# Layer norms: inverse root by logarithm and exponential on ACT in place of square root and reciprocal

## The chip, the cores and the metric

One core of one Trainium2 chip. The metric is the device time in microseconds of one execution of the whole program, median of the runs. The engines are named as in the profile: PE is TensorE, DVE VectorE, ACT ScalarE, POOL GpSimd, SP SyncE; a queue of an engine has a q behind its name.

## The reference

The program computes one encoder layer for 256 prompt tokens and 1024 sample tokens of width 1024: half a SwiGLU, a token mixer (gated linear attention and RWKV-7 side by side), cross-attention into 256 memory tokens each, half a SwiGLU. Each of the four sublayers ends in a layer norm, and the memory tokens go through one more:

```
def _layer_norm(x, g, b, eps=LN_EPS):
    xf = x.astype(jnp.float32)
    mu = jnp.mean(xf, axis=-1, keepdims=True)
    var = jnp.mean(jnp.square(xf - mu), axis=-1, keepdims=True)
    return ((xf - mu) * lax.rsqrt(var + eps) * g + b).astype(x.dtype)

def layer(x, mem, l):
    x = _layer_norm(alpha * x + 0.5 * _swiglu(x, ...), ln_ffn1_g[l], ln_ffn1_b[l])
    tm = _token_mix(x, ...)
    x = _layer_norm(alpha * x + tm, ln_mix_g[l], ln_mix_b[l])
    ca = _memory_attn(x, mem, ...)
    x = _layer_norm(alpha * x + ca, ln_ca_g[l], ln_ca_b[l])
    x = _layer_norm(alpha * x + 0.5 * _swiglu(x, ...), ln_ffn2_g[l], ln_ffn2_b[l])
    return x
```

## The kernel before

All 1280 tokens lie side by side; a tensor of tokens has the model width on 128 partitions in eight blocks (KT) and the tokens along the free dimension. The program is a row of phases. Each opens a block in which every engine has its own list of instructions, written out by hand, and the engines wait for each other by semaphores; at the end of a phase all engines meet. Nothing is reordered: an engine works its list in the order of the code.

`norm_phase` (L443 on) is called five times: ln1 (after the first SwiGLU), memln (the memory tokens, 512 of them, so two tiles), ln2 (after the token mixer's output), ln3 (after attention; it also multiplies the result for the next residual, L511) and ln4 (the end; it writes the output to memory tile by tile and makes no split copies). The other four end in a high part (L549, a cast on ACT) and a low part (L508, on DVE) for the next phase's matmuls. A phase goes over tiles of 256 tokens (NT), five of them except in memln, with two buffers for the squares, the inverse roots and the sums in PSUM. For a tile:

- PE sums the eight blocks with a matrix of 1/1024 (L470), so that the mean stands on every partition.
- DVE subtracts the mean (`centre`, L491).
- ACT squares the centred tile (`square`, L531), eight blocks in one instruction.
- PE sums the squares in the same way (L481): the variance group, 16 matmul instructions in the trace.
- ACT takes the square root of variance plus epsilon out of PSUM (L538), DVE its reciprocal (L496).
- DVE scales the tile (L499). Gain and bias follow: blocks 4 to 7 on DVE (L503), blocks 0 to 3 on ACT (L543).
- ACT casts the high part (L549), DVE subtracts it for the low part (L508).

The order on ACT is: root of tile s, square of tile s+1, affine of tile s, cast of tile s. The order on DVE is: centre of tile s+1, reciprocal, scaling and affine of tile s, low part of tile s-1. PE makes the mean of tile s+1 before the variance of tile s.

ACT's functions come from tables that are loaded by an instruction of their own (ACT_TABLE_LOAD), which is not in the source: the compiler puts it ahead of an activation whose function is not in the table loaded before. It has the line number of that activation. In the mixin phase (L1204, L1206) the program has a logarithm that is followed by an exponential with a factor of -0.5; a tanh stands at L1173 and the softmax's exponential at L1966.

Of the kernel before, what the change touches and what calls it, by code (L numbers as in the profile page):

```python
# [15 lines left out]
ACT = mybir.ActivationFunctionType  # L16
# [421 lines left out]
def norm_phase(nc, tag, acc, ones, vecs, gain, bias, tokens=T, scale=1.0, xh=None, xl=None, after=1.0, out_d=None, weights=None):  # L438

    steps = tokens // NT
    with ExitStack() as ctx:  # L443
        m = Memory(nc, ctx, tag)
        squares = m.sb("squares", [P, 2, KT, NT])
        rstd = m.sb("rstd", [P, 2, NT])
        eps = m.sb("eps", [P, 1])
        ps = m.psum()
        mean_done, centred, squared, var_done = m.sem("mean_done"), m.sem("centred"), m.sem("squared"), m.sem("var_done")
        rooted, rstd_done, scaled, affine_a, affine_v = m.sem("rooted"), m.sem("rstd_done"), m.sem("scaled"), m.sem("affine_a"), m.sem("affine_v")  # L450
        high, low, const_set, stored = m.sem("high"), m.sem("low"), m.sem("const_set"), m.sem("stored")
        HALF = KT // 2
        block = ctx.enter_context(nc.Block())

        def tok(s):
            return slice(s * NT, (s + 1) * NT)

        def mean_ps(s):
            return ps[:, s % 2 * BANK:s % 2 * BANK + NT]

        def var_ps(s):
            return ps[:, (2 + s % 2) * BANK:(2 + s % 2) * BANK + NT]

        @block.tensor
        def _(pe):
            def mean(s):
                if s >= 2:
                    pe.wait_ge(centred, s - 1)
                for k in range(KT):
                    mm = nc.tensor.matmul(mean_ps(s), ones[:], acc[:, k, tok(s)], start=(k == 0), stop=(k == KT - 1))  # L470
                mm.then_inc(mean_done, 1)

            mean(0)
            for s in range(steps):
                if s + 1 < steps:
                    mean(s + 1)
                pe.wait_ge(squared, s + 1)
                if s >= 2:
                    pe.wait_ge(rooted, s - 1)
                for k in range(KT):  # L480
                    mm = nc.tensor.matmul(var_ps(s), ones[:], squares[:, s % 2, k, :], start=(k == 0), stop=(k == KT - 1))  # L481
                mm.then_inc(var_done, 1)

        @block.vector
        def _(dve):

            nc.vector.memset(eps[:], LN_EPS / scale ** 2).then_inc(const_set, 1)

            def centre(s):
                dve.wait_ge(mean_done, s + 1)  # L490
                nc.vector.tensor_tensor(acc[:, :, tok(s)], acc[:, :, tok(s)],  # L491
                                        mean_ps(s).unsqueeze(1).broadcast_to([P, KT, NT]), ALU.subtract).then_inc(centred, 1)

            def normalise(s):
                dve.wait_ge(rooted, s + 1)
                nc.vector.reciprocal(rstd[:, s % 2, :], rstd[:, s % 2, :]).then_inc(rstd_done, 1)  # L496
                dve.wait_ge(rstd_done, s + 1)
                dve.wait_ge(squared, s + 1)
                nc.vector.tensor_tensor(acc[:, :, tok(s)], acc[:, :, tok(s)],  # L499
                                        rstd[:, s % 2, :].unsqueeze(1).broadcast_to([P, KT, NT]), ALU.mult).then_inc(scaled, 1)  # L500
                dve.wait_ge(scaled, s + 1)
                for k in range(HALF, KT):
                    nc.vector.tensor_scalar(acc[:, k, tok(s)], acc[:, k, tok(s)], vecs[:, gain + k:gain + k + 1],  # L503
                                            vecs[:, bias + k:bias + k + 1], ALU.mult, ALU.add).then_inc(affine_v, 1)

            def finish(s):
                dve.wait_ge(high, s + 1)
                nc.vector.tensor_tensor(xl[:, :, tok(s)], acc[:, :, tok(s)], xh[:, :, tok(s)], ALU.subtract).then_inc(low, 1)  # L508
                if after != 1.0:
                    dve.wait_ge(low, s + 1)  # L510
                    nc.vector.tensor_scalar(acc[:, :, tok(s)], acc[:, :, tok(s)], after, None, ALU.mult)  # L511

            centre(0)
            for s in range(steps):
                if s + 1 < steps:
                    centre(s + 1)
                normalise(s)
                if s >= 1 and out_d is None:
                    finish(s - 1)
            if out_d is None:  # L520
                finish(steps - 1)

        @block.scalar
        def _(act):
            act.wait_ge(const_set, 1)

            def square(s):
                act.wait_ge(centred, s + 1)  # L528
                if s >= 2:
                    act.wait_ge(var_done, s - 1)  # L530
                nc.scalar.activation(squares[:, s % 2], acc[:, :, tok(s)], ACT.Square).then_inc(squared, 1)  # L531

            square(0)
            for s in range(steps):
                act.wait_ge(var_done, s + 1)
                if s >= 2:
                    act.wait_ge(scaled, s - 1)
                nc.scalar.activation(rstd[:, s % 2, :], var_ps(s), ACT.Sqrt, bias=eps[:]).then_inc(rooted, 1)  # L538
                if s + 1 < steps:
                    square(s + 1)  # L540
                act.wait_ge(scaled, s + 1)
                for k in range(HALF):
                    nc.scalar.activation(acc[:, k, tok(s)], acc[:, k, tok(s)], ACT.Identity,  # L543
                                         bias=vecs[:, bias + k:bias + k + 1],
                                         scale=vecs[:, gain + k:gain + k + 1]).then_inc(affine_a, 1)
                if out_d is None:
                    act.wait_ge(affine_v, HALF * (s + 1))
                    act.wait_ge(affine_a, HALF * (s + 1))
                    nc.scalar.copy(xh[:, :, tok(s)], acc[:, :, tok(s)]).then_inc(high, 1)  # L549

        if out_d is None:
            @block.sync
            def _(sp):
                weights.start(sp)
        else:
            @block.sync
            def _(sp):
                for s in range(steps):
                    sp.wait_ge(affine_a, HALF * (s + 1))
                    sp.wait_ge(affine_v, HALF * (s + 1))  # L560
                    sp.dma_start(out_d[:, :, tok(s)], acc[:, :, tok(s)]).then_inc(stored, 16)
                sp.wait_ge(stored, 16 * steps)
# [1449 lines left out]
def memory_phases(nc, a, vecs, kv_d, mem, ones):  # L2012

    with ExitStack() as ctx:
        m = Memory(nc, ctx, "mem")
        mh, ml = m.sb("h", [P, KT, MEM_T], F32R), m.sb("l", [P, KT, MEM_T], F32R)
        weights = LinearWeights(nc, ctx, "kv", a["ca_w_kv"])
        norm_phase(nc, "memln", mem, ones, vecs, VEC["mem_ln_g"], VEC["mem_ln_b"], tokens=MEM_T, xh=mh, xl=ml, weights=weights)
        linear_phase(nc, "kv", weights, 2 * KT, mh, ml, ((0, MEM_T),), "store", kv_d)
# [21 lines left out]
def build(nc, a, out_d):  # L2041
# [5 lines left out]
    with ExitStack() as ctx:  # L2047
# [5 lines left out]
        with ExitStack() as parts:  # L2053
            mp = Memory(nc, parts, "x1")
            xh, xl = mp.sb("xh", [P, KT, T], F32R), mp.sb("xl", [P, KT, T], F32R)
            with ExitStack() as hold:
                weights = FfnWeights(nc, hold, "ffn1", a["ffn1_w_in"], a["ffn1_w_out"])
                load_phase(nc, a["x"], a["vecs"], acc, xh, xl, vecs, weights)
                ffn_phase(nc, "ffn1", weights, xh, xl, acc)
            weights = LinearWeights(nc, parts, "mixin", a["mix_w_in"])  # L2060
            norm_phase(nc, "ln1", acc, mean_ones, vecs, VEC["ln_ffn1_g"], VEC["ln_ffn1_b"], scale=0.5, xh=xh, xl=xl, weights=weights)
            mixin_phase(nc, weights, a, xh, xl, acc[:], resid_d, proj_d, pack_d, vecs, side_d[0], side_d[1])
# [135 lines left out]
```

## Time and profile before

| | |
|---|---|
| median of 3 runs | 4022.18 us (4020.4 to 4022.59) |
| the profiled execution | 4018.0 us, span 4015.9 us |
| busy, share of the span | PE 89%, PEld 76%, DVE 47%, ACT 23%, POOL 6% |
| ACT | 907.2 us busy, 1305 instructions |
| DVE | 1877.7 us busy, 2717 instructions |
| reciprocals L496 | 22, 38.5 us |
| roots L538 | 22, 10.3 us |
| table loads | 34, of 1283 ns each |

The span goes from the first to the last instruction that the trace holds. A share of busy time is an average over all phases. For a phase whose engines take turns, the timeline of each engine tells more: it lists the instructions by start and length, with the idle time before each and what ended it, in brackets; where there is no bracket the engine went on at once.

### The profile page before, as it was taken

The page shows a single profiled execution, that of the slowest core. Times are in us where ns is not written, and L with a number is a line of the kernel's source. Part 1 is how long each engine was busy: PE and PEld are TensorE (multiplying, and loading weights), DVE is VectorE, ACT ScalarE, POOL GpSimd, SP SyncE. Part 2 cuts the span into 40 slices and gives each one's busy share as a digit, 9 for nine tenths or more (in the row PEclk, how much of TensorE's full clock was granted, in tenths as well). Part 3 has the DMA queues.
Part 4 walks back from the last instruction along what each step waited for, and adds up shares of the span by engine and source line. Part 5 has one row for each costly group of instructions (what it writes and reads, how often), then busy time and mean ns, then how long its engine had stood idle before and what let it go on. Part 6 is the DMA issues. An engine that isn't in the chain of part 4 may idle for free. (4 is left out here: it accounts for less than half of the span.)

```text
span 4015.9 us, 68299 instructions
## 1 busy us (share of the span) xinstructions
PE 3581.0 (89%) x28536; PEld 3056.6 (76%) x28536; DVE 1877.7 (47%) x2717; ACT 907.2 (23%) x1305; POOL 225.8 (6%) x348
## 2 busy tenths in 40 slices
PE   6999999998899972789999579788879999999997
PEld 5888888887677852788988368677767888888885
DVE  4544445445466017655655421503154454444546
ACT  2111111112333124533322430313131111111112
POOL 0000000000000004422221100000000000000000
PEclk9999999999899986989989789898989999999999
DMA  2100101000254320032221240010101001010001
GB/s 111 47 31 31 47 31 43 36 21 11 100 138 130 119 115 0 26 113 77 96 77 45 89 156 24 27 49 10 42 16 58 31 32 46 31 47 31 31 21 53
DMA packets 66873, 225.08 MB, mean 56 GB/s; under 512 B 4608, under 2 KB 30592, under 8 KB 60416
## 3 DMA queue, kind: packets, MB, share of 16 engines
q1 hardware_dynamic: 62656, 210.28, 15.3%
q10 hardware_dynamic: 4032, 12.06, 0.8%
q8 instruction: 149, 2.44, 0.3%
q14 instruction: 36, 0.29, 0.0%
HBM read 175.45 MB, written 46.87 MB: 55 GB/s over the span
## 5 line engine op out<-in xcount | busy, mean ns | idle before, releaser
L293 DVE TENSOR_TENSOR main_acc<-main_acc,ffn_psum 128x512 f32<-128x512 f32 (+1 forms) x1056 | 617.6, 598 | 854.5 <-PE ffn_psum L216 853.9
L205 PE MATMUL ffn_psum<-x_xh,ffn_wi_h 128*128 128x512 f32 (+1 forms) x2112 | 525.1, 357 | 49.3 <-DVE ffn_wi_l L282 49.3
L205 PE MATMUL ffn_psum<-x_xh,ffn_wi_l 128*128 128x512 f32 (+1 forms) x2112 | 525.0, 357 | 0.0
L205 PE MATMUL ffn_psum<-x_xl,ffn_wi_h 128*128 128x512 f32 (+1 forms) x2112 | 525.0, 357 | 0.0
L205 PEld LDWEIGHTS ffn_psum<-x_xh,ffn_wi_h 128*128 128x128 f32 x2112 | 372.5, 188 | 117.3 <-DVE ffn_wi_l L282 49.7
L205 PEld LDWEIGHTS ffn_psum<-x_xh,ffn_wi_l 128*128 128x128 f32 x2112 | 349.8, 188 | 60.6
L205 PEld LDWEIGHTS ffn_psum<-x_xl,ffn_wi_h 128*128 128x128 f32 x2112 | 349.3, 188 | 61.2
L216 PE MATMUL ffn_psum<-ffn_hid_h,ffn_wo_h 128*128 128x512 f32 (+1 forms) x1056 | 380.9, 361 | 12.7 <-DVE ffn_hid_l L301 10.0
L216 PE MATMUL ffn_psum<-ffn_hid_h,ffn_wo_l 128*128 128x512 f32 (+1 forms) x1056 | 378.3, 358 | 0.0
L216 PE MATMUL ffn_psum<-ffn_hid_l,ffn_wo_h 128*128 128x512 f32 (+1 forms) x1056 | 377.2, 357 | 0.0
L257 ACT CAST ffn_hid_h<-ffn_hid 128x1280 fp32r<-128x1280 f32 x44 | 55.7, 1266 | 1090.6 <-DVE ffn_hid L299 1090.6
L216 PEld LDWEIGHTS ffn_psum<-ffn_hid_h,ffn_wo_h 128*128 128x128 f32 x1056 | 199.2, 189 | 62.6 <-DVE main_acc L293 12.0
L216 PEld LDWEIGHTS ffn_psum<-ffn_hid_h,ffn_wo_l 128*128 128x128 f32 x1056 | 199.3, 189 | 31.7
L216 PEld LDWEIGHTS ffn_psum<-ffn_hid_l,ffn_wo_h 128*128 128x128 f32 x1056 | 199.6, 189 | 16.7
L1101 PE MATMUL mixin_psum<-x_xh,mixin_w_h 128*128 128x512 f32 (+1 forms) x648 | 186.0, 395 | 15.2 <-DVE mixin_w_l L1236 15.2
L253 ACT ACTIVATE ffn_hid<-ffn_psum 128x1280 f32<-128x1280 f32 x44 | 54.6, 1242 | 494.9 <-PE ffn_psum L205 494.9
L1101 PE MATMUL mixin_psum<-x_xl,mixin_w_h 128*128 128x512 f32 (+1 forms) x648 | 162.0, 358 | 0.0
L1101 PE MATMUL mixin_psum<-x_xh,mixin_w_l 128*128 128x512 f32 (+1 forms) x648 | 161.8, 358 | 0.0
L1101 PEld LDWEIGHTS mixin_psum<-x_xh,mixin_w_h 128*128 128x128 f32 x648 | 113.2, 189 | 55.8 <-issue 23.0
L1482 PE MATMUL rws_psum<-rws_br,rws_n_t 64*64 64x64 f32 x3200 | 135.2, 220 | 5.2 <-DVE rws_n_t L1681 1.0
L1619 ACT COPY rws_br<-rws_psum 128x256 f32<-128x256 f32 x200 | 75.1, 376 | 269.3 <-DVE rws_n_sb L1679 266.9
L1482 PEld LDWEIGHTS rws_psum<-rws_br,rws_n_t 64*64 64x64 f32 x3200 | 124.6, 134 | 14.6 <-ACT rws_br L1619 6.2
(303 smaller groups left out, 5493.2 us busy)
## 6 DMA issues: line engine op xcount, KB each, us to landing
ffn_w_raw_in<-ffn_w_in_dram SPq DMA_DIRECT2D x44, 1024.0 KB, 5.9
rws_pack<-pack SPq DMA_DIRECT2D x40, 900.0 KB, 6.3
ffn_w_raw_out<-ffn_w_out_dram SPq DMA_DIRECT2D x44, 512.0 KB, 3.7
mixin_w_raw<-mix_w_in_dram SPq DMA_DIRECT2D x27, 512.0 KB, 3.6
pack<-mixin_pack SPq DMA_DIRECT2D x4, 2580.0 KB, 15.2
kv_w_raw<-ca_w_kv_dram SPq DMA_DIRECT2D x16, 512.0 KB, 3.6
pack<-mixin_pack SPq DMA_DIRECT2D x4, 1920.0 KB, 12.3
proj<-mixin_low ACTq DMA_DIRECT2D x12, 640.0 KB, 3.0
```

The costliest lines, as they stand in the source:

```text
L205: mm = nc.tensor.matmul(ps[:, at + c * BANK:at + c * BANK + tn], w[:, slot, cols], x[:, k, t0:t0 + tn], start=(k == 0 and j == 0), stop=(k ...
L216: mm = nc.tensor.matmul(ps[:, at:at + tn], w[:, slot, o * P:(o + 1) * P], h[:, t0:t0 + tn], start=(j == 0), stop=(j == 2))
L253: nc.scalar.activation(hid[:], ps[:, gate_at:gate_at + T], ACT.Silu).then_inc(silu_done, 1)
L257: nc.scalar.copy(hid_h[:], hid[:]).then_inc(hid_high, 1)
L293: nc.vector.tensor_tensor(acc[:, o, t0:t0 + tn], acc[:, o, t0:t0 + tn], ps[:, at:at + tn], ALU.add).then_inc(added, 1)
L1101: mm = nc.tensor.matmul(slot(n)[:, t0:t0 + tn], w[:, n % 2, k * P:(k + 1) * P], x[:, k, t0:t0 + tn], start=(k == 0 and j == 0), stop=(k == ...
L1482: mm = nc.tensor.matmul(left(RL[d])[own(s), q], n_t[d][own(s), q], now_r[own(s), q], start=False, stop=True, skip_group_check=True)
L1619: nc.scalar.copy(br[d][m % 2][:, :, 0], left(RL[d])).then_inc(r_set[d], 1)
```

## The change

In `norm_phase` the square root becomes a logarithm of the same input with the same bias, and a second activation in place follows it, the exponential with the factor -0.5, which gives the inverse root. The semaphore `rooted` now counts the exponentials; `rstd_done`, which ordered DVE's reciprocal and its scaling, is gone with the reciprocal, and `logged` takes its place between the two activations. All five norms use it.

```
--- before.py
+++ after.py
@@ -447,7 +447,7 @@
         eps = m.sb("eps", [P, 1])
         ps = m.psum()
         mean_done, centred, squared, var_done = m.sem("mean_done"), m.sem("centred"), m.sem("squared"), m.sem("var_done")
-        rooted, rstd_done, scaled, affine_a, affine_v = m.sem("rooted"), m.sem("rstd_done"), m.sem("scaled"), m.sem("affine_a"), m.sem("affine_v")
+        rooted, logged, scaled, affine_a, affine_v = m.sem("rooted"), m.sem("logged"), m.sem("scaled"), m.sem("affine_a"), m.sem("affine_v")
         high, low, const_set, stored = m.sem("high"), m.sem("low"), m.sem("const_set"), m.sem("stored")
         HALF = KT // 2
         block = ctx.enter_context(nc.Block())
@@ -493,8 +493,6 @@
 
             def normalise(s):
                 dve.wait_ge(rooted, s + 1)
-                nc.vector.reciprocal(rstd[:, s % 2, :], rstd[:, s % 2, :]).then_inc(rstd_done, 1)
-                dve.wait_ge(rstd_done, s + 1)
                 dve.wait_ge(squared, s + 1)
                 nc.vector.tensor_tensor(acc[:, :, tok(s)], acc[:, :, tok(s)],
                                         rstd[:, s % 2, :].unsqueeze(1).broadcast_to([P, KT, NT]), ALU.mult).then_inc(scaled, 1)
@@ -535,7 +533,9 @@
                 act.wait_ge(var_done, s + 1)
                 if s >= 2:
                     act.wait_ge(scaled, s - 1)
-                nc.scalar.activation(rstd[:, s % 2, :], var_ps(s), ACT.Sqrt, bias=eps[:]).then_inc(rooted, 1)
+                nc.scalar.activation(rstd[:, s % 2, :], var_ps(s), ACT.Ln, bias=eps[:]).then_inc(logged, 1)
+                act.wait_ge(logged, s + 1)
+                nc.scalar.activation(rstd[:, s % 2, :], rstd[:, s % 2, :], ACT.Exp, scale=-0.5).then_inc(rooted, 1)
                 if s + 1 < steps:
                     square(s + 1)
                 act.wait_ge(scaled, s + 1)
```

On ACT the order of the compiled program in ln1, first two tiles, before; ln_rstd is the inverse root, ln_psum holds the variance, main_acc the tile, x_xh its high part:

```order
L531 ACTIVATE ln_squares<-main_acc 128x2048
L538 ACT_TABLE_LOAD
L538 ACTIVATE ln_rstd<-ln_psum,ln_eps 128x256
L531 ACTIVATE ln_squares<-main_acc 128x2048
L543 ACTIVATE main_acc<-main_acc,main_vecs 128x256 x4
L549 CAST x_xh<-main_acc 128x8x256
L538 ACTIVATE ln_rstd<-ln_psum,ln_eps 128x256
```

and with the change, the same two tiles:

```order
L529 ACTIVATE ln_squares<-main_acc 128x2048
L536 ACT_TABLE_LOAD
L536 ACTIVATE ln_rstd<-ln_psum,ln_eps 128x256
L538 ACT_TABLE_LOAD
L538 ACTIVATE ln_rstd<-ln_rstd 128x256
L529 ACTIVATE ln_squares<-main_acc 128x2048
L543 ACTIVATE main_acc<-main_acc,main_vecs 128x256 x4
L549 CAST x_xh<-main_acc 128x8x256
L536 ACT_TABLE_LOAD
L536 ACTIVATE ln_rstd<-ln_psum,ln_eps 128x256
L538 ACT_TABLE_LOAD
L538 ACTIVATE ln_rstd<-ln_rstd 128x256
```

Where there was one load for the phase, there is now one ahead of the logarithm (L536) and one ahead of the exponential (L538) of every tile, in all five norms: 44, where the norms had four. The square of the next tile has moved behind the second load and the exponential. In the whole program the list of ACT has 72 loads in place of 34; besides those of the norms, the loads at L1173 and L1966 are gone.

On ACT in the last norm, ln4, tiles 3 and 4 with the change (there is no cast here):

```order
L529 ACTIVATE ln_squares<-main_acc 128x2048
L543 ACTIVATE main_acc<-main_acc,main_vecs 128x256 x4
L536 ACT_TABLE_LOAD
L536 ACTIVATE ln_rstd<-ln_psum,ln_eps 128x256
L538 ACT_TABLE_LOAD
L538 ACTIVATE ln_rstd<-ln_rstd 128x256
L543 ACTIVATE main_acc<-main_acc,main_vecs 128x256 x4
```

The square ahead of the affine is that of the last tile; before the change it stood right behind one square root. On DVE the reciprocal alone is gone, and the scaling (now L497) waits for the exponential; the lists of PE, POOL and SP are as they were.

## Rows read from the trace of the kernel before

**Rows 1.** The view by stretches, all five norm phases: sum and mean of each engine's busy us.

```profile
sum 299.00, PE 178.43 PEld 146.30 DVE 217.49 ACT 136.17 POOL 2.88; mean PE 35.69 PEld 29.26 DVE 43.50 ACT 27.23 POOL 0.58
```

**Rows 2.** Timeline of DVE in ln1: start us, us, engine line op out<-in, count [idle before <-releaser].

```profile
984.57 2.29 DVE L499 TENSOR_TENSOR main_acc<-main_acc,ln_rstd 128x2048 f32<-128x2048 f32 x1
...
993.16 2.29 DVE L499 TENSOR_TENSOR main_acc<-main_acc,ln_rstd 128x2048 f32<-128x2048 f32 x1
...
1002.96 2.29 DVE L499 TENSOR_TENSOR main_acc<-main_acc,ln_rstd 128x2048 f32<-128x2048 f32 x1
...
1010.99 1.75 DVE L496 RECIPROCAL ln_rstd<-ln_rstd 128x256 f32<-128x256 f32 x1
1012.76 2.29 DVE L499 TENSOR_TENSOR main_acc<-main_acc,ln_rstd 128x2048 f32<-128x2048 f32 x1
...
1021.38 2.29 DVE L499 TENSOR_TENSOR main_acc<-main_acc,ln_rstd 128x2048 f32<-128x2048 f32 x1
```

**Rows 3.** Timeline of ACT in ln1, one tile, same columns.

```profile
1001.30 1.91 ACT L531 ACTIVATE ln_squares<-main_acc 128x2048 f32<-128x2048 f32 x1 [1.37 <-DVE main_acc L491]
1005.29 2.07 ACT L543 ACTIVATE main_acc<-main_acc,main_vecs 128x256 f32<-128x256 f32 x4 [2.08 <-DVE main_acc L499]
1007.45 1.90 ACT L549 CAST x_xh<-main_acc 128x2048 fp32r<-128x2048 f32 x1
1009.25 0.47 ACT L538 ACTIVATE ln_rstd<-ln_psum,ln_eps 128x256 f32<-128x256 f32 x1
```

**Rows 4.** Timeline of ACT in the mixin phase.

```profile
1120.97 1.28 ACT L1204 ACT_TABLE_LOAD   x1
1122.26 1.28 ACT L1204 ACTIVATE mixin_pack<-mixin_pack 128x1280 f32<-128x1280 f32 x1
1123.56 1.28 ACT L1206 ACT_TABLE_LOAD   x1
```

**Rows 5.** Groups of instructions by line, ACT: count | busy us, mean ns | idle before.

```profile
L1599 ACT ACTIVATE rws_decayed<-rws_pack 128x260 f32<-128x260 f32 x40 | 16.5, 412 | 0.0
```

**Rows 6.** Timeline of ACT in ln2, its first tile.

```profile
2525.49 0.47 ACT L538 ACTIVATE ln_rstd<-ln_psum,ln_eps 128x256 f32<-128x256 f32 x1 [3.81 <-PE ln_psum L481]
```

**Rows 7.** Timeline of PE: variance groups in ln1 and ln3.

```profile
993.19 3.72 PE L481 MATMUL ln_psum<-ln_squares,main_mean_ones 128*128 128x256 f32 x16 [0.60 <-ACT ln_squares L531]
...
2985.69 6.12 PE L481 MATMUL ln_psum<-ln_squares,main_mean_ones 128*128 128x256 f32 x16 [4.16 <-ACT ln_squares L531]
```

**Rows 8.** Timeline of DVE in memln: the scaling of its two tiles.

```profile
2265.95 2.29 DVE L499 TENSOR_TENSOR memory_tokens<-memory_tokens,memln_rstd 128x2048 f32<-128x2048 f32 x1
...
2274.53 2.29 DVE L499 TENSOR_TENSOR memory_tokens<-memory_tokens,memln_rstd 128x2048 f32<-128x2048 f32 x1
```

**Rows 9.** Timeline of DVE in ln3: the scaling of tiles 0, 1, 3 and 4.

```profile
2965.74 2.29 DVE L499 TENSOR_TENSOR main_acc<-main_acc,ln_rstd 128x2048 f32<-128x2048 f32 x1
...
2974.33 2.29 DVE L499 TENSOR_TENSOR main_acc<-main_acc,ln_rstd 128x2048 f32<-128x2048 f32 x1
...
2996.46 2.29 DVE L499 TENSOR_TENSOR main_acc<-main_acc,ln_rstd 128x2048 f32<-128x2048 f32 x1
...
3005.32 2.29 DVE L499 TENSOR_TENSOR main_acc<-main_acc,ln_rstd 128x2048 f32<-128x2048 f32 x1
```

**Rows 10.** Timeline of DVE in ln4: the scaling of tiles 0, 3 and 4.

```profile
3974.74 2.29 DVE L499 TENSOR_TENSOR main_acc<-main_acc,ln_rstd 128x2048 f32<-128x2048 f32 x1
...
3997.55 2.29 DVE L499 TENSOR_TENSOR main_acc<-main_acc,ln_rstd 128x2048 f32<-128x2048 f32 x1
...
4005.40 2.29 DVE L499 TENSOR_TENSOR main_acc<-main_acc,ln_rstd 128x2048 f32<-128x2048 f32 x1
```

**Rows 11.** Timeline of PE in ln4: the last variance group.

```profile
3997.84 5.23 PE L481 MATMUL ln_psum<-ln_squares,main_mean_ones 128*128 128x256 f32 x16 [3.88 <-ACT ln_squares L531]
```

**Rows 12.** Timeline of ACT after the tanh (mixin phase) and at the first softmax.

```profile
1078.58 1.33 ACT L1157 ACTIVATE mixin_low<-mixin_psum,mixin_stay 128x1280 f32<-128x1280 f32 x1 [8.02 <-DMA proj<-mixin_low]
...
2726.72 0.47 ACT L1966 ACTIVATE attn_probs<-attn_psum,attn_neg 128x256 f32<-128x256 f32 x1 [6.72 <-DVE attn_neg L1997]
```

More of the change, by code:

```diff
@@ L449, in norm_phase @@
         mean_done, centred, squared, var_done = m.sem("mean_done"), m.sem("centred"), m.sem("squared"), m.sem("var_done")
-        rooted, rstd_done, scaled, affine_a, affine_v = m.sem("rooted"), m.sem("rstd_done"), m.sem("scaled"), m.sem("affine_a"), m.sem("affine_v")
+        rooted, logged, scaled, affine_a, affine_v = m.sem("rooted"), m.sem("logged"), m.sem("scaled"), m.sem("affine_a"), m.sem("affine_v")
         high, low, const_set, stored = m.sem("high"), m.sem("low"), m.sem("const_set"), m.sem("stored")
@@ L495, in normalise @@
                 dve.wait_ge(rooted, s + 1)
-                nc.vector.reciprocal(rstd[:, s % 2, :], rstd[:, s % 2, :]).then_inc(rstd_done, 1)
-                dve.wait_ge(rstd_done, s + 1)
                 dve.wait_ge(squared, s + 1)
@@ L537, in _ @@
                     act.wait_ge(scaled, s - 1)
-                nc.scalar.activation(rstd[:, s % 2, :], var_ps(s), ACT.Sqrt, bias=eps[:]).then_inc(rooted, 1)
+                nc.scalar.activation(rstd[:, s % 2, :], var_ps(s), ACT.Ln, bias=eps[:]).then_inc(logged, 1)
+                act.wait_ge(logged, s + 1)
+                nc.scalar.activation(rstd[:, s % 2, :], rstd[:, s % 2, :], ACT.Exp, scale=-0.5).then_inc(rooted, 1)
                 if s + 1 < steps:
```

## The prediction

> **What bounds the kernel now.** The page's busy shares come first: TensorE (PE) is busy for most of the span, but the change touches only the five normalisation phases, so the share over the whole run says nothing; what counts is who is waited for there. The sum over the five stretches shows some 299 us, DVE busy for 217 of them and ACT for 136 [rows 1]. No engine fills them: a norm phase is a ring of short steps that hand one tile of 256 tokens round PE, ACT and DVE.
>
> Next the timeline of DVE. I follow one landmark, the start of the scaling (L499), tile by tile. In ln1 it comes at 984.57, 993.16, twice 9.80 later, and at 1021.38 [rows 2]: intervals of 8.59, 9.80, 9.80 and 8.62, together 36.81 us. In the intervals of 9.80 the reciprocal has no idle time before it, though it takes its input from ACT: DVE is the bound there, and the reciprocal, 1.75 us and 1.77 to 1.79 to the scaling's start, is part of it. In the first and last interval DVE has one operation less, and the tile waits for ACT to come round.
>
> The timeline of ACT shows its round in ln1: square 1.91, affine 2.07, cast 1.90, square root 0.47, with waits of 1.37 and 2.08 between [rows 3]. So ACT has slack now, but less than the change asks of it.
>
> **The change, part by part.** Removed: 22 square roots on ACT and 22 reciprocals on DVE. Added: 22 logarithms and 22 exponentials on ACT. With them come 44 table loads: in the compiled order a load stands ahead of every logarithm and of every exponential, and six loads elsewhere go. TensorE, GpSimd and the queues keep their order.
>
> *Price of a load.* The mixin phase has the same pair, logarithm then exponential, with a load ahead of each. The load runs from 1120.97 for 1.28, the logarithm starts at 1122.26, takes 1.28, and the next load starts at 1123.56, 0.02 after its end [rows 4]. A load overlaps nothing on ACT and has no gap of note round it: 1.283 + 0.03.
>
> The Trainium skill ("ScalarE: Activation LUTs", section "What ACT_TABLE_LOAD costs") gives 1283 ns for the load and adds about 1380 ns of drain for each switch. The rows agree with the first figure and show 0.02 us in place of the second. With the drain the sum below would be larger by 2 x 1.38 in each of 17 intervals and 1.38 in each of five first tiles, some +54 us; I count it as a rival of 1%.
>
> *Price of the functions.* The logarithm has the square root's shape and operands: 0.47. The exponential reads and writes a 128x256 tile in SBUF; the nearest row is an exponential of 128x260 there at 0.412 [rows 5], so 0.40. Bounds: 0.40 and 0.47, the latter if it costs as much as reading PSUM with a bias. That is at most +1.5 us over 22.
>
> *First tile of a phase.* The load for the logarithm stands before a wait that is already there (the variance sums; 3.81 us of idle in ln2, the one phase without a load now [rows 6]) and is hidden. From the root instruction's start to the scaling: before 0.47 + 0.04 + 1.79 = 2.30, after 0.47 + 0.02 + 1.283 + 0.01 + 0.40 + 0.04 = 2.22. Gain 0.08 per phase.
>
> *Interval with a cast (ln1, memln, ln2, ln3).* From one scaling to the next, ACT now goes: scaling 2.29, 0.04, affine and the wait for its own end 2.16, cast 1.90, 0.02, load and gap 1.29, logarithm and gap 0.49, load and gap 1.30, exponential 0.40, 0.04: 9.93. The square (1.91) runs beside the scaling and fits. DVE would need 9.80 - 1.79 = 8.01, in ln3 (one more multiplication) 9.28: it is no longer the bound. PE's variance group must be done when the first load ends: from the exponential's start 0.30 (0.40 less the 0.10 by which ACT's instructions overlap, as cast and root do, [rows 3]), 1.91, 0.04 and the group, against 8.13, so groups up to 5.9 us are hidden. They take 3.72 after a short idle time, 6.12 at the worst [rows 7], which costs 0.2; the cover is gone if they get slower still (rival C).
>
> - ln1: 4 x 9.93 - 36.81 - 0.08 = +2.8.
> - ln2: same tiles, same operations: +2.8.
> - memln has two tiles, so one interval: 8.58 now [rows 8]. 9.93 - 8.58 - 0.08 = +1.3.
> - ln3: 8.59, twice 11.07, 8.86, sum 39.58 [rows 9]. There DVE was far the bound, so its relief pays for the loads: 39.72 - 39.58 - 0.08 = +0.1.
>
> *ln4* has no cast and no split: 7.60 three times (22.81 in all), then 7.85 [rows 10]. ACT's round there is 9.93 less the cast and the wait ahead of it, 7.94, and that is the bound of three intervals: 23.82 - 22.81 = +1.0. The last interval goes through PE: exponential 0.30, square 1.91, 0.04, variance group 5.23 [rows 11], 0.04, logarithm 0.49, load 1.29: 9.30 against 7.85, +1.45. This is the new wait of the change: the square of tile s+1 is queued on ACT behind load and exponential of tile s, and PE waits for it. If that group were warm (3.72), the interval would be ACT's 7.94, 1.36 less. ln4: +2.4.
>
> *Loads that go.* Six are gone: four ahead of the square roots (hidden behind the variance wait), one before the tanh in the mixin phase and one before the first softmax. After the tanh ACT waits 8.02 for a transfer that doesn't depend on it; before the softmax ACT sits idle for 6.72 with the load done [rows 12]. Both are worth nothing.
>
> **Sum:** 2.8 + 2.8 + 1.3 + 0.1 + 2.4 = +9.4 us. It was made on the profiled execution (4018.0, its span plus 2.1). The median of the runs is 4022.18, 4.2 above that; I put the sum on the median: 4031.6.
>
> **The rivals.**
>
> A. *The first load of each pair hides behind the cast*, ending not slower. Point of decision: whether a load can run while the instruction ahead of it still does. Then ACT's round is 8.64. ln1 and ln2: 4 x 8.64 - 36.81 - 0.08 = -2.3 each; memln 0; ln3, DVE-bound at 9.28 twice, -3.8; ln4, ring through PE at 7.79 three times and 9.30, +1.9. Together -6.5: 4016, within the noise. For it: ACT overlaps its instructions, the root starts 0.10 before the cast has ended [rows 3]. Against it: the load in the mixin phase starts after the end of what is ahead [rows 4]. 5%.
>
> B. *No load between logarithm and exponential*, faster. If one table serves both, the ACT round is below 8 and DVE or PE's group bounds the intervals at some 8.1: ln1 and ln2 4 x 8.1 - 36.81 - 1.3 = -5.7 each (the first tile is shorter by a load, 1.3), memln -1.8, ln3 -6.1, ln4 -4.5: -24, 3998. The trace pairs the two functions in the mixin phase and loads before both [rows 4], and the compiled order of the change has the 44 loads. The Trainium skill (the same page, section "Table sets: the hidden batching unit") says a set with both functions exists, so that one load would do for the pair; by that rule the time would be this rival's. The loads of [rows 4] do not bear it out for this program. 3%.
>
> C. *The variance groups get slower*, since PE idles longer before them. A group wholly at the pace of the slowest matmuls is about 7.2, twice 3.6; the ring through PE is then 11.3 instead of 9.93. Two intervals in each of ln1, ln2 and ln3, one in memln, and 2.0 in the last of ln4: 7 x 1.4 + 2.0 = +11.8 on top, 4043. For it: 3.72 against 6.12 after 0.60 and 4.16 of idle [rows 7]. Against it: 6.12 is the slowest of the 22 groups, and it needs more than 0.2 us beyond that to matter. 10%.
>
> **How the numbers follow.** Forecast 81%, A 5%, B 3%, C 10%, the drain 1%. The likeliest time is 4031.6. Range: below, the warm group in ln4 (-1.4), shorter gaps in the rounds, and the scatter of the runs (2.2 between the three) give 4026; above, the dearer exponential (+1.5), a dozen groups at 6.12 (+2), the scatter, and a part of C give 4039. About 0.2%, 8.0 us, is what a measurement of this kernel tells from no change; the forecast lies just above it, so of its 81 I put 60 above and 21 within. Slower 60 + 10 + 1 = 0.71; the same 21 + 5 = 0.26; faster 0.03.
>
> **What would show it.** ACT's table loads 72 instead of 34. Intervals between scalings of 9.9 in ln1, ln2, ln3 and memln, 7.9 in ln4 with a last one near 9.3; DVE idle before every scaling, released by the exponential. ln3 unchanged in length: if it shrinks, ACT's round is shorter than I think. Loads that start before the cast ends mean A; a single load per phase, B; variance groups above 6.2 us, C. A longer stretch outside the norm phases would mean that I missed a consumer.

## The result and the profile after

| | median | runs |
|---|---|---|
| before | 4022.52 us | 20, 4013.03 to 4027.59 |
| with the change | 4035.53 us | 20, 4026.29 to 4044.67 |
| ratio | 1.0033 | 95% interval 1.0026 to 1.0040 |

The change costs 13 us by the medians, and 10.5 to 16 by the interval; the forecast was 9.4. A second set of 12 runs of it (the first experiment) gave 1.0023 (1.0014 to 1.0032), or 9.3 us by the ratio and 8.3 by the medians; the two intervals share 10.5 to 13. The profiled execution of the change took 4035.65 us, its span 4033.5.

The view by line shows what was added on ACT and what became of DVE. As in [rows 5], a line ends in count, busy us, mean ns and the idle time before:

```profile
L536 ACT ACT_TABLE_LOAD x22 | 28.2, 1283 | 0.4
L538 ACT ACT_TABLE_LOAD x22 | 28.2, 1283 | 0.4
...
L536 ACT ACTIVATE ln_rstd<-ln_psum,ln_eps 128x256 f32<-128x256 f32 x20 | 9.5, 473 | 12.2 <-PE ln_psum L481 12.0
...
L538 ACT ACTIVATE ln_rstd<-ln_rstd 128x256 f32<-128x256 f32 x20 | 8.3, 416 | 0.2
```

```profile
L497 DVE TENSOR_TENSOR main_acc<-main_acc,ln_rstd 128x2048 f32<-128x2048 f32 x20 | 45.8, 2292 | 62.1 <-ACT ln_rstd L538 62.1
```

The 44 loads are there, 28.2 us before the logarithms and as much before the exponentials. The 20 scalings of the token norms, which used to follow DVE's own reciprocal at once, now wait 62.1 us for ACT's exponential. DVE has lost its work and gained waiting.

The timeline of ACT in ln1, one round, answers to [rows 3]:

```profile
995.92 2.07 ACT L543 ACTIVATE main_acc<-main_acc,main_vecs 128x256 f32<-128x256 f32 x4 [0.56 <-DVE main_acc L497]
998.08 1.90 ACT L549 CAST x_xh<-main_acc 128x2048 fp32r<-128x2048 f32 x1
1000.00 1.28 ACT L536 ACT_TABLE_LOAD   x1
1001.29 0.47 ACT L536 ACTIVATE ln_rstd<-ln_psum,ln_eps 128x256 f32<-128x256 f32 x1
1001.79 1.28 ACT L538 ACT_TABLE_LOAD   x1
1003.08 0.42 ACT L538 ACTIVATE ln_rstd<-ln_rstd 128x256 f32<-128x256 f32 x1
1003.40 1.89 ACT L529 ACTIVATE ln_squares<-main_acc 128x2048 f32<-128x2048 f32 x1
1005.86 2.08 ACT L543 ACTIVATE main_acc<-main_acc,main_vecs 128x256 f32<-128x256 f32 x4 [0.56 <-DVE main_acc L497]
```

The cast ends at 999.98, the load begins at 1000.00, and nothing on ACT is idle until the affine waits 0.56 for DVE's scaling. From one affine to the next it is 9.94: the round of the prediction, part for part, with the exponential at 0.42 where 0.40 was taken.

The timeline of DVE, scalings of ln1, for [rows 2]:

```profile
983.65 2.29 DVE L497 TENSOR_TENSOR main_acc<-main_acc,ln_rstd 128x2048 f32<-128x2048 f32 x1 [4.60 <-ACT ln_rstd L538]
...
993.60 2.29 DVE L497 TENSOR_TENSOR main_acc<-main_acc,ln_rstd 128x2048 f32<-128x2048 f32 x1 [4.04 <-ACT ln_rstd L538]
...
1003.53 2.29 DVE L497 TENSOR_TENSOR main_acc<-main_acc,ln_rstd 128x2048 f32<-128x2048 f32 x1 [1.82 <-ACT ln_rstd L538]
...
1013.46 2.29 DVE L497 TENSOR_TENSOR main_acc<-main_acc,ln_rstd 128x2048 f32<-128x2048 f32 x1 [1.83 <-ACT ln_rstd L538]
...
1023.39 2.29 DVE L497 TENSOR_TENSOR main_acc<-main_acc,ln_rstd 128x2048 f32<-128x2048 f32 x1 [4.02 <-ACT ln_rstd L538]
```

Four even intervals of 9.93 to 9.95, where there were 8.59, 9.80, 9.80 and 8.62; each scaling has idle time before it. In ln4, for [rows 10] and [rows 11]:

```profile
3989.70 2.29 DVE L497 TENSOR_TENSOR main_acc<-main_acc,ln_rstd 128x2048 f32<-128x2048 f32 x1 [4.60 <-ACT ln_rstd L538]
...
4013.54 2.29 DVE L497 TENSOR_TENSOR main_acc<-main_acc,ln_rstd 128x2048 f32<-128x2048 f32 x1 [2.04 <-ACT ln_rstd L538]
...
4023.04 2.29 DVE L497 TENSOR_TENSOR main_acc<-main_acc,ln_rstd 128x2048 f32<-128x2048 f32 x1 [5.79 <-ACT ln_rstd L538]
```

```profile
4007.41 3.72 PE L481 MATMUL ln_psum<-ln_squares,main_mean_ones 128*128 128x256 f32 x16 [0.77 <-ACT ln_squares L529]
4015.36 5.41 PE L481 MATMUL ln_psum<-ln_squares,main_mean_ones 128*128 128x256 f32 x16 [4.22 <-ACT ln_squares L529]
```

Three intervals take 23.84, or 7.95 each, and the last 9.50, behind a variance group of 5.41.

### The profile page after: what moved, and what is told of

It reads as the page before. It is cut to its first block and busy times, and to the rows that moved or that the text cites. A ratio compares the mean times of both kernels' runs of the same rounds, so it can differ in the third digit from the quotient of the medians.

```text
span 4033.5 us, 68337 instructions
## 1 busy us (share of the span) xinstructions
PE 3589.7 (89%) x28536; PEld 3063.0 (76%) x28536; DVE 1840.3 (46%) x2695; ACT 964.7 (24%) x1365; POOL 225.8 (6%) x348
## 5 line engine op out<-in xcount | busy, mean ns | idle before, releaser
L216 PE MATMUL ffn_psum<-ffn_hid_h,ffn_wo_h 128*128 128x512 f32 (+1 forms) x1056 | 381.1, 361 | 12.7 <-DVE ffn_hid_l L301 10.0
```

The lines of the kernel that those rows point to most:

```text
L216: mm = nc.tensor.matmul(ps[:, at:at + tn], w[:, slot, o * P:(o + 1) * P], h[:, t0:t0 + tn], start=(j == 0), stop=(j == 2))
```

## The experiments

All ratios are to the kernel before, on the same chip; differences in us are between medians unless said otherwise. The intervals quoted are from the start of one scaling to that of the next. "First tile" is the time from the norm's first instruction on DVE (the memset of epsilon) to its first scaling, worked out from the timelines in the same way.

**The change again.** No edit.

> The change once more, nothing edited. Theory (the table loads in ACT's round are the whole cost, the rest of the 13 us is scatter): intervals between scalings 9.93 in ln1, memln, ln2 and ln3, 7.95 in ln4 with a last one of 9.3 to 9.5, as in the first profile; the RWKV scan phase anywhere from 490 to 495 us; time 9 to 13 us above before (ratio 1.0022 to 1.0033). Rival (some 4 us come from outside the norms, caused by the change): the RWKV scan again near 494.9 us against 490.8, and a ratio of 1.0033 or more.

Measured: 4032.79 us, ratio 1.0023 (1.0014 to 1.0032). The intervals came as in the first profile: 9.93 to 9.96, ln2's last one 10.32 in both, and 7.95 with 9.50 at the end of ln4.

The RWKV scan phase, from its first instruction to the next phase's, took 488.65 us, a little below the range expected, where the first profile of the change had 494.94 and that of before 490.77. Two profiles of one kernel thus differ by 6.3 there, more than the 4.2 by which the change seemed to lengthen it, so those 4.2 need no cause in the change. The theory holds.

**One table for both functions.** One instruction more per norm:

```diff
         @block.scalar
         def _(act):
+            nc.scalar.preload_act_table_set("natural_log_exp_and_others")
             act.wait_ge(const_set, 1)
```

> The change with one instruction more per norm, at its start on ACT: load the table that holds both logarithm and exponential; the 44 loads of the pairs are then not there, five loads in their place. Theory (the loads are the cost): intervals of some 8.0 to 8.6 in ln1 and ln2, 9.3 twice in ln3, 6.5 to 8 in ln4, first tile 1.3 earlier; -24 us against before, 3998, ratio 0.994. Rival (the two dependent activations on ACT are the cost, or DVE's relief is worth nothing): intervals stay within 0.5 of before, ratio 0.998 to 1.002.

Measured: 3999.87 us, ratio 0.9946 (0.9932 to 0.9961), 24.6 us below before by the medians and 21.7 by the ratio. The timeline of ACT in ln1:

```profile
986.00 1.90 ACT L550 CAST x_xh<-main_acc 128x2048 fp32r<-128x2048 f32 x1
987.81 0.47 ACT L537 ACTIVATE ln_rstd<-ln_psum,ln_eps 128x256 f32<-128x256 f32 x1
988.31 0.42 ACT L539 ACTIVATE ln_rstd<-ln_rstd 128x256 f32<-128x256 f32 x1
988.63 1.89 ACT L530 ACTIVATE ln_squares<-main_acc 128x2048 f32<-128x2048 f32 x1
```

The logarithm starts 0.09 before the cast has ended, and the exponential follows 0.03 after the logarithm. The two dependent activations cost 0.82 us from the logarithm's start to the square's; with the loads they cost 3.40 from the load's start (1000.00 to 1003.40 above). The timeline of DVE, ln1 and ln3:

```profile
988.75 2.29 DVE L497 TENSOR_TENSOR main_acc<-main_acc,ln_rstd 128x2048 f32<-128x2048 f32 x1 [1.34 <-ACT ln_rstd L539]
...
996.78 2.28 DVE L497 TENSOR_TENSOR main_acc<-main_acc,ln_rstd 128x2048 f32<-128x2048 f32 x1
...
1004.80 2.28 DVE L497 TENSOR_TENSOR main_acc<-main_acc,ln_rstd 128x2048 f32<-128x2048 f32 x1
...
1013.27 2.29 DVE L497 TENSOR_TENSOR main_acc<-main_acc,ln_rstd 128x2048 f32<-128x2048 f32 x1 [2.58 <-ACT ln_rstd L539]
...
2967.55 2.28 DVE L497 TENSOR_TENSOR main_acc<-main_acc,ln_rstd 128x2048 f32<-128x2048 f32 x1
...
2976.83 2.28 DVE L497 TENSOR_TENSOR main_acc<-main_acc,ln_rstd 128x2048 f32<-128x2048 f32 x1
```

In ln1 the intervals are 7.25 (from a first scaling at 981.50), 8.03, 8.02 and 8.47, and the scalings at 996.78 and 1004.80 have no idle time before them: DVE is the bound again, at the 8.01 that the prediction had for DVE without its reciprocal; in ln3 at 9.28, as worked out. Some intervals lie outside what was expected: the first ones of ln1 and ln2, at 7.25 for 8.0 to 8.6, and ln4's last, at 8.22 for at most 8. The kernel differs from the change in nothing but the loads, and it is 33 us faster than the change (4032.79 on the same chip). The loads are the whole loss, and they hide a gain of 22 to 25 us.

**Three loads a tile.**

```diff
+                nc.scalar.preload_act_table(ACT.Sqrt)
                 act.wait_ge(var_done, s + 1)
                 if s >= 2:
                     act.wait_ge(scaled, s - 1)
                 nc.scalar.activation(rstd[:, s % 2, :], var_ps(s), ACT.Ln, bias=eps[:]).then_inc(logged, 1)
```

> The change with one load more ahead of each logarithm (a table that is not used), so three loads a tile. Theory (ACT's round is the bound and a load overlaps nothing): 1.29 us in each of 16 intervals (four each in ln1, ln2 and ln3, one in memln, three in ln4; the last of ln4 goes through PE and the first tiles wait for the variance anyway), +20.6 over the change, ratio to before 1.008. Rival (a load runs beside something): intervals as in the change, ratio 1.003.

Measured: 4047.43 us, ratio 1.0058 (1.0036 to 1.0079) from four runs; its profile has a span of 4049.9 against 4029.2 of the change on that chip, 20.6 more. Timeline of DVE, ln1:

```profile
983.36 2.29 DVE L497 TENSOR_TENSOR main_acc<-main_acc,ln_rstd 128x2048 f32<-128x2048 f32 x1 [4.60 <-ACT ln_rstd L539]
...
994.59 2.29 DVE L497 TENSOR_TENSOR main_acc<-main_acc,ln_rstd 128x2048 f32<-128x2048 f32 x1 [5.32 <-ACT ln_rstd L539]
...
1005.81 2.29 DVE L497 TENSOR_TENSOR main_acc<-main_acc,ln_rstd 128x2048 f32<-128x2048 f32 x1 [3.11 <-ACT ln_rstd L539]
```

All intervals of ln1, memln, ln2 and ln3 are 11.22 to 11.24: one load more, 1.29 us more. ln4 went from 33.34 to 38.45 from first to last scaling, 1.2 more than the 3 x 1.29 expected: its last interval grew too, from 9.50 to 10.47, and one of the others took 9.50. The intervals add 21.5 us over the five norms, so the mechanism stands. The time does not confirm its size: it is 14.6 above the change's median, and the expected ratio of 1.008 lies just outside the interval. In this profile the five first tiles gave back 2.9 us (74.6, for 77.5 with the change); whether more was given back elsewhere, four runs from 4038.72 to 4058.36 can't settle.

**The reciprocal put back as dead work.** DVE takes the reciprocal of a tile that nothing reads, ahead of its wait:

```diff
             def normalise(s):
+                dve.wait_ge(idle_set, s + 1)
+                nc.vector.reciprocal(idle[:], idle[:]).then_inc(idle_set, 1)
                 dve.wait_ge(rooted, s + 1)
```

> The change with the reciprocal put back on DVE as dead work on a tile that nothing reads, ahead of its wait for the exponential. Theory (ACT bounds the intervals, so DVE's relief is worth something in ln3 only): intervals of ln1, ln2, memln and ln4 unchanged (9.93 and 7.95), two of ln3 grow from 9.93 to 11.07: +2.3 over the change, ratio to before 1.003 to 1.004. Rival (DVE is still a bound): 1.8 us in every interval, +30 over the change, ratio 1.011.

Measured: 4039.27 us, ratio 1.0037 (1.0025 to 1.0049). Timeline of DVE in ln1, then in ln3:

```profile
1002.12 1.74 DVE L499 RECIPROCAL ln_idle<-ln_idle 128x256 f32<-128x256 f32 x1
1004.03 2.29 DVE L502 TENSOR_TENSOR main_acc<-main_acc,ln_rstd 128x2048 f32<-128x2048 f32 x1 [0.17 <-ACT ln_rstd L543]
...
1013.97 2.29 DVE L502 TENSOR_TENSOR main_acc<-main_acc,ln_rstd 128x2048 f32<-128x2048 f32 x1 [0.17 <-ACT ln_rstd L543]
...
2996.53 2.29 DVE L502 TENSOR_TENSOR main_acc<-main_acc,ln_rstd 128x2048 f32<-128x2048 f32 x1 [2.37 <-ACT ln_rstd L543]
...
3007.48 2.23 DVE L502 TENSOR_TENSOR main_acc<-main_acc,ln_rstd 128x2048 f32<-128x2048 f32 x1
...
3018.36 2.23 DVE L502 TENSOR_TENSOR main_acc<-main_acc,ln_rstd 128x2048 f32<-128x2048 f32 x1
```

In ln1 the dead reciprocal fits into the wait, 0.17 us are left of it, and the interval stays 9.94. In ln3 the two middle intervals are 10.95 and 10.88, without idle time. So 1.75 us of DVE's work per tile, if it doesn't wait for the exponential, are free wherever ACT is the bound, and in ln3 they cost about what was forecast (+2.0 for +2.3). The old reciprocal stood elsewhere, between ACT's result and the scaling, on the ring itself; what it would cost there with the loads was not run. memln's interval came out at 10.83, which was not expected: its second variance group took 6.74 after 4.09 of idle, past the 5.9 that ACT's round hides, and the logarithm waited 0.91 for it (rival C, in one place). All intervals together grew by 2.6; the medians differ by 6.5, but the two intervals of the ratio overlap.

**Before again.** No edit; it asks why the first tiles of the change differed from the forecast (below).

> The kernel before once more, nothing edited. In the two profiles of the change the time from a norm's start to its first scaling is the same to 0.1 us (14.0, 16.9, 17.0, 15.5, 14.0 us for ln1, memln, ln2, ln3, ln4), and it differs from before's (15.8, 15.5, 14.1, 15.5, 14.1), where it was forecast 0.08 shorter. Theory (it belongs to the kernel: the pace at which PE begins hangs on the timing of what runs ahead): before's five values again, to 0.2. Rival (chance of a run): at least two of the five differ by over 1 us. The RWKV scan phase anywhere from 488 to 497 us by either. Ratio 1.000.

Measured: ratio 0.9996 (0.9985 to 1.0007). Two of the five first tiles differ by 1.44: memln 16.98 for 15.54, ln2 15.54 for 14.10. The intervals are those of before, to 0.04. The theory falls and the rival holds: the length of a first tile can differ from run to run of one kernel. The timeline of PE shows where, in ln2's first two mean groups, before and before again:

```profile
2513.65 7.15 PE L470 MATMUL ln_psum<-main_acc,main_mean_ones 128*128 128x256 f32 x32 [2.82 <-PEq L78]
```

```profile
2519.96 8.59 PE L470 MATMUL ln_psum<-main_acc,main_mean_ones 128*128 128x256 f32 x32 [2.82 <-PEq L78]
```

The same work after the same idle time takes 1.44 more. The other three first tiles came out as before, to 0.01. RWKV scan: 494.77, for 490.77.

**The joint table everywhere.** The same explicit load ahead of the other pairs of logarithm and exponential, on top of the second experiment; the load in the preparation of the linear attention, as an example:

```diff
+            nc.scalar.preload_act_table_set("natural_log_exp_and_others")
             softplus(0)
```

> The joint table of the second run, and the same explicit load also ahead of the other pairs of logarithm and exponential (mixin phase, preparation and finish of the linear attention, finish of the RWKV group): 21 loads in the program in place of 33. Theory (a load costs its 1.29 us only where ACT is waited for): 4 to 10 us below the second run, most of it in the preparation of the linear attention, nothing in the mixin phase, where PE is the bound; ratio to before 0.992 to 0.9935. Rival (loads outside the norms are hidden): as the second run, 0.9946.

Measured: 3991.25 us, ratio 0.9920 (0.9902 to 0.9938), the lowest ratio of all, 32 us below before. Its interval overlaps a little with that of the second experiment, which ran on another chip. Timeline of ACT in the preparation of the linear attention, second experiment first, then this one:

```profile
1514.37 1.28 ACT L698 ACT_TABLE_LOAD   x1
1515.66 1.27 ACT L698 ACTIVATE glap_b<-glap_b 128x1280 f32<-128x1280 f32 x1
1516.95 1.28 ACT L709 ACT_TABLE_LOAD   x1
1518.25 0.24 ACT L709 ACTIVATE gla_decay<-main_acc 128x20 f32<-128x20 f32 x1
```

```profile
1513.26 1.27 ACT L698 ACTIVATE glap_b<-glap_b 128x1280 f32<-128x1280 f32 x1
1514.43 0.22 ACT L709 ACTIVATE gla_decay<-main_acc 128x20 f32<-128x20 f32 x1
```

The logarithm (L698) and the exponential behind it (L709) stand without loads in the second view. From phase start to phase start, against the second experiment's profile, the preparation fell by 3.9 us, the finish of the linear attention by 1.2, that of the RWKV group by 2.9; together 8.0, in the 4 to 10 expected. The mixin phase did not fall (+0.15), though it lost four loads; PE is busy for 432 of 448 us there, which fits the view that PE is its bound.

**Warm variance groups.** Matmuls whose result nothing reads, on the change:

```diff
+FILL = {(2, True): 8, (4, True): 24, (4, False): 14}
...
+                for k in range(FILL.get((s, out_d is None), 0)):
+                    nc.tensor.matmul(ps[:, 4 * BANK:4 * BANK + P], ones[:], ones[:], start=True, stop=True)
                 pe.wait_ge(squared, s + 1)
```

> The change with idle matmuls on PE (ones by ones into a bank that nothing reads) ahead of the variance group of tiles 2 and 4, in ln4 of tile 4 alone, so many that they end before the squares do. Theory (the last interval of ln4 goes through PE and its length hangs on the variance group's pace): variance groups of 3.6 to 3.8 us throughout, the last interval of ln4 7.95 in place of 9.50, that of ln2 9.93 in place of 10.32, all others unchanged: about -2 us against the change, which the time alone can hardly tell. Rival (that interval is long for another reason): 9.5 again, or longer by what the idle matmuls take.

Measured: 4035.22 us, ratio 1.0026 (1.0016 to 1.0037). Timeline of PE in ln4, then of DVE in ln4:

```profile
4007.84 3.29 PE L481 MATMUL ln_psum<-main_mean_ones 128*128 128x128 f32 x28
4012.23 3.72 PE L486 MATMUL ln_psum<-ln_squares,main_mean_ones 128*128 128x256 f32 x16 [1.11 <-ACT ln_squares L534]
```

```profile
4010.41 2.29 DVE L502 TENSOR_TENSOR main_acc<-main_acc,ln_rstd 128x2048 f32<-128x2048 f32 x1 [2.05 <-ACT ln_rstd L543]
...
4018.36 2.29 DVE L502 TENSOR_TENSOR main_acc<-main_acc,ln_rstd 128x2048 f32<-128x2048 f32 x1 [4.24 <-ACT ln_rstd L543]
```

With PE busy until 1.11 us before it, the last variance group takes 3.72, and the last interval of ln4 is 7.95 in place of 9.50; the last one of ln2 is 9.94 in place of 10.32 (2565.01 to 2574.95). Not all came as expected: ln1 and ln2 now had the slow group at tile 3 (5.35 and 5.41 after 2.78 idle), where it stays hidden. In ln3 the group of tile 3 took 3.72 after the same 2.78 idle. In time, nothing can be told.

## Why the prediction was right

**Bound and price.** The round of ACT was the step on which all rested, and it holds: 1.28 per load with 0.02 and 0.01 round it, 9.93 per interval with a cast, 7.95 without. The third experiment adds a load and finds 1.29 more; the second takes two away and finds DVE the bound in the middle intervals of ln1, ln2 and ln3. By the Trainium skill's figure ("ScalarE: Activation LUTs", section "What ACT_TABLE_LOAD costs"), which adds a drain of about 1380 ns to each switch, an interval would have been 12.7, an estimate; the trace does not agree, at 9.93.

**Sum by norms.** From first to last scaling, summed over its intervals, in us:

| | ln1 | memln | ln2 | ln3 | ln4 | sum |
|---|---|---|---|---|---|---|
| before | 36.81 | 8.58 | 36.78 | 39.59 | 30.66 | 152.4 |
| forecast | 39.72 | 9.93 | 39.72 | 39.72 | 33.12 | 162.2 |
| with the change | 39.75 | 9.94 | 40.13 | 39.73 | 33.34 | 162.9 |
| the change again | 39.77 | 9.94 | 40.14 | 39.76 | 33.36 | 163.0 |
| one table | 31.77 | 8.22 | 31.77 | 35.11 | 28.94 | 135.8 |

The forecast misses by 0.7. Of that, 0.2 is the last interval of ln4, and 0.4 is that of ln2, 10.32, behind a variance group that is longer than the 5.9 that stay hidden (rival C, in one place); it is this row of PE:

```profile
2570.48 6.23 PE L481 MATMUL ln_psum<-ln_squares,main_mean_ones 128*128 128x256 f32 x16 [6.22 <-ACT ln_squares L529]
```

**ln3** is unchanged, as the sum had it: DVE's relief pays for the loads there. The fourth experiment shows that the relief of DVE's own round is worth something in ln3 alone. It does not test the other half of the relief, that the reciprocal no longer stands on the ring between ACT's result and the scaling.

**ln4's last interval** goes through PE: 9.50 for 9.30, and 7.95 once the group is warm, as the text had it.

**Mis-sized: the first tiles.** They were put at -0.08 each. The part that the change touches is right: from the logarithm to the scaling 981.41 to 983.65, 2.24, against 2.30. But the whole first tile hangs on the pace of PE's first two mean groups, which the sum took as they were in the one profile of before. In us:

| first tile | ln1 | memln | ln2 | ln3 | ln4 | sum |
|---|---|---|---|---|---|---|
| before | 15.79 | 15.54 | 14.10 | 15.49 | 14.10 | 75.0 |
| before again | 15.79 | 16.98 | 15.54 | 15.49 | 14.10 | 77.9 |
| with the change | 14.04 | 16.89 | 16.99 | 15.57 | 14.04 | 77.5 |
| the change again | 14.04 | 16.94 | 17.01 | 15.50 | 14.04 | 77.5 |

Against the first profile the change seems to lose 2.5 us here, against the second it gains 0.4. Only memln and ln2 are shown to differ within one kernel. ln1 is 15.79 in both profiles of before and 14.04 in all five of the kernels with loads for every tile (the change twice, three loads, dead reciprocal, warm groups): 1.75 less, which may belong to the change and which no run explains. The view by stretches shows what differs, ln2's first mean group, before and with the change (the clock granted to PE is the third number from the end):

```profile
2513.50:2517.40 3.90, 3.75 (x18) 3.34 (x19) 0.08 (x2) 0.00 (x0) 0.00 (x0) 1.00 0.72 231
```

```profile
2521.70:2528.50 6.80, 6.68 (x17) 5.45 (x18) 0.06 (x2) 0.00 (x0) 0.00 (x0) 0.55 0.46 154
```

PE had been idle for 2.82 us in both, and its two mean groups took 10.10 with the change, for the 7.15 shown above. Before, the group ran at 1.00, 2.4 GHz; with the change at 0.55 on average, most of it at 1.2 GHz, and this stretch of it took 6.7 in place of 3.7.

So the intervals give +10.5 us, which is in both measured intervals; the 13.0 of the first runs and the 9.3 of the second lie round it. The whole norm phases say the same: together they took 280.5 and 283.4 us in the two profiles of before, 293.5 and 293.6 in the two of the change, 10 to 13 more. That the 2.5 between 10.5 and 13.0 is chance of the first tiles and of the RWKV scan (488.7 to 497.0 over the nine profiles), I argue from those rows and have not shown. That the sum comes so near owes something to luck: the first tiles were put at -0.4 in all, and the two profiles of before differ by 2.9 there.

**Rivals.** A fell: no load starts before the cast has ended. B fell for this program and is right as a mechanism, since the explicit load makes it true: 24.6 below before, for the 24 worked out. The Trainium skill's rule ("ScalarE: Activation LUTs", section "Table sets: the hidden batching unit"), that one load serves logarithm and exponential, agrees with the trace of the second experiment, where five explicit loads stand in place of the 44. [rows 4] and the 44 loads show that in this program it has to be asked for. C came in single groups and cost 0.4. The two loads that went, before the tanh and the softmax, moved nothing: mixin -0.3 and attention -0.1 us.

## What to carry to other kernels

Count the table loads in the compiled order before an activation is added, and price them into the round of the engine that bears them: a load stands alone, 1.3 us, so a function that costs 0.4 us costs 1.7 when it brings its table along. Two functions that alternate, tile by tile, should share a table; if the compiler doesn't choose the one that holds both, load it by name at the start of the phase. Work taken off an engine beside the ring of waits is worth something only in the stages where that engine is the bound (here ln3, until the loads went); an instruction on the ring itself, as the scaling is here (the affine waits 0.56 us for it), is part of every round.

## What was not expected of the hardware

The first mean groups of a norm run at either clock level after the same idle time (two groups take 7.14 or 8.83 us after 2.05 in ln1, 7.15, 8.59 or 10.10 after 2.82 in ln2), and a first tile is 14.0 to 17.1 us long by that (12.8 to 15.8 in the two kernels with the joint table). For memln and ln2 it is not a property of the kernel: they changed between two profiles of the same kernel. For ln1 that is open, since all profiles of one kernel agree there. And 14 matmuls that nothing reads, placed ahead of ln4's last group, kept it at 3.72 where it had been 5.41.
